# Cross attention through two products of its weights with the memory, with memory keys and values made in half 2 and kept in DRAM

## The chip, the cores and the metric

One Trainium2 chip, eight cores, one sequence of the batch on each; the cores exchange nothing. The metric is the device time of the slowest core in microseconds. The kernel before takes 1017.49 us (median of three runs, 1017.09 to 1018.23).

## What is computed

One decoder layer on x of 2048 tokens by 1024 features and a memory `mem` of 256 tokens by 1024. It is built of a sliding-window attention (8 heads of 64) beside a gated linear recurrence (4 heads of 128, chunks of 64), their joint projection `w_out`, a cross attention on the memory, a SwiGLU and a last norm. What the change is about:

```python
hq = rms_norm(x, norm_xattn[l])
mn = rms_norm(mem, norm_mem[l])
xq = (hq @ w_xq[l]).reshape(B, S, X_HEADS, X_HEAD_DIM)      # 4 heads of 256
xk, xv = jnp.split(mn @ w_xkv[l], 2, axis=-1)
xs = einsum('bqhd,bkhd->bhqk', xq, xk) * (X_HEAD_DIM ** -0.5)
xp = softmax(xs, axis=-1)
xo = einsum('bhqk,bkhd->bqhd', xp, xv).reshape(B, S, D_MODEL)
x = x + xo @ w_xo[l]
```

Per head the scores are hq (Wq Kᵀ) and the output is xp (V Wo), so the two products in brackets can be made once for all tokens: A is 1024 by 256 per head, B is 256 by 1024 per head.

## The kernel before, in words

**Order of the work.** The five engines' programs are written out by hand (`pe_program`, `act_program`, `dve_program`, `pool_program`, `sp_program`), tied by counted semaphores; each engine runs its list in order. Tokens go in four groups of 512. `half(hi)`, run for hi = 0 to 7, does half a group of attention (two blocks of 128 tokens), two heads of recurrence of one group, and other work in ten places between them: `slots(hi)` lists it (the qkv projections of the next group in odd halves, `wout` of an earlier group in halves 4, 6 and 7, the heads' value projections `hv`; in half 2 all but the two `hv` are empty). After half 7 comes a **tail**: the last two heads (14, 15) of the recurrence, with keys (`xk`, 8 projections of 256 columns) and values (`xv`, 4 of 512 columns by 8 matmuls) of the memory between their parts. Then the **loop** over 16 items (group g, head h of the cross attention): per item two query projections `xq` for the next item (16 matmuls of 512 columns), `x_scores` (4), two `x_fill` (8 each: `wout(3, ·)` while g = 0, else `xo(g - 1, ·)`, L478), and `x_av` (2 for the softmax sums, 4 for the output). After items 1, 3, 6, 9 and 13 (`XSUMS`) follow 8 matmuls that sum squares for a norm, and DVE normalises in item 2, 5, 8, 10 and 14 (`XNORM`, `scaled`, L1248). Then xo(3, ·), the feed-forward part and the last norm, which the change leaves alone.

**Buffers.** Projections, `wout` and `xo` take PSUM banks 0 to 2 in turn (`P.dense`); PE waits until the bank's last result was taken out, by ACT (`copy_out`, L938) or by DVE (`add_x`, L1318, L1327). Weights lie in 22 slots of W, one unit of 128 by 1024 bf16 each, loaded from f32 by POOL (`load`, L1629): POOL waits in its own program for the slot to be free, and every later step of POOL waits behind that. Slots 0 to 15 hold the recurrence's weights, slots 16 to 21 are a ring of six (`RINGPOS`). In `half`, POOL first loads the first six ring units, then makes the scaled states of the last half's two heads (`hg_states`, L1651: one step behind each of DVE's `hg_rec`, L1354; PE's `hg_O` needs them) and two carries (L1659), loads the rest, and then gates the new heads (`hg_gate`, L1636, L1641). The squares of the loop's norms are POOL's too (`squares`, L1710), those of the halves ACT's (`half_squares`, L914). SP issues all other transfers in order.

**The steps named later.** `norm_root` (L904, L907) turns sums into 1/rms on ACT; `tables` (L1275 on) makes the rotary angles on DVE; `hg_SS` (L575) sums squares of a head; `swa_mask` (L1392) is DVE's mask in the attention; the exponentials of the cross attention are at L1187, their scaling by 1/sum at L1545.

```python
def x_fill(n, k):
    g, h = ITEMS[n]
    if g == 0:
        wout(3, 2 * h + k)
    else:
        xo(g - 1, 2 * h + k)
```

Of the kernel before, what the change touches and what calls it, by code (L numbers as in the profile page):

```python
# [266 lines left out]
XQSLOT = [8, 9, 10, 11, 6, 7, 4, 5]  # L267


def slot_of(key):  # L270
# [7 lines left out]
    if kind == "xk":  # L278
        return 6 + key[1]
    if kind == "xv":  # L280
        return key[1]
    if kind == "xq":
        return XQSLOT[key[1]]
    if kind in ("wout", "xo"):
        return 12 + key[-1]
    return (4 + key[1]) % NSLOT
# [1642 lines left out]
```

## Time and profile before

| | |
|---|---|
| median of three runs | 1017.49 us |
| the profiled execution's own time | 1018.32 us |
| its span on the slowest core (7) | 1017.3 us |
| spans of the eight cores | 1013.4 to 1017.3 us |
| mean granted TensorE clock, eight cores | 0.977 to 0.979 of full speed |
| PE busy | 958.3 us (94%) |
| DVE, ACT, POOL busy | 481.0, 407.1, 233.0 us |
| chain that ended last: share of PE | 86% |

The profile is of one execution, taken on its slowest core. A busy PE is an instruction in flight; matmuls overlap, so their number times their mean duration is more than the busy time. A stage's length is read from windows of the span, an engine's order of work from its timeline, and the idle time in square brackets stands with what ended it.

### The profile page before, as it was taken

The numbers are of one execution on the slowest core, as the hardware profiler recorded it, in microseconds if no ns is written. First come the engines' busy times: TensorE is split into PE (matmuls) and PEld (weight loads), VectorE is DVE, ScalarE is ACT, GpSimd is POOL, SyncE is SP. The second block draws the span as 40 slices with busy tenths as digits, with TensorE's granted clock in tenths as the row PEclk, the third lists the DMA queues.
The fourth block names the chain that finished last, engine by engine and source line by source line (L and its number), as shares of the span: only waits on it lengthen the run. The fifth ranks groups of instructions, "written<-read, shape, count | busy, mean of one in ns | idle before, by whom it ended". The sixth has DMA issues, their size and how long they took to land.

```text
span 1017.3 us, 17406 instructions; the slowest of 8 cores (1013.4 to 1017.3 us)
## 1 busy us (share of the span) xinstructions
PE 958.3 (94%) x5270; PEld 461.1 (45%) x5270; DVE 481.0 (47%) x836; ACT 407.1 (40%) x741; POOL 233.0 (23%) x379
## 2 busy tenths in 40 slices
PE   2987979999999998999999999999999999999996
PEld 0544445455454543444444444444444444444444
DVE  3256578588568555446455221233211243211367
ACT  4375877887787642333345111100111100111243
POOL 5042244345346264332122100000000100000000
PEclk9977979999999998999999999999999999999998
DMA  8991033443646685100074522222122321000026
GB/s 171 179 222 26 16 63 107 78 74 107 148 77 102 129 135 94 21 1 1 1 113 66 92 41 42 42 37 35 26 38 42 43 45 28 1 1 1 1 97 234
DMA packets 40071, 70.70 MB, mean 69 GB/s; under 512 B 3888, under 2 KB 9776, under 8 KB 39984
## 3 DMA queue, kind: packets, MB, share of 16 engines
q0 software_dynamic: 25488, 45.82, 28.7%
q1 hardware_dynamic: 14496, 23.76, 7.3%
q8 instruction: 49, 0.80, 0.3%
q14 instruction: 38, 0.31, 0.1%
HBM read 106.33 MB, written 8.39 MB: 113 GB/s over the span
## 4 chain that ended last, share of the span: by engine, by line
PE 86%; DVE 6%; issue 4%; ACT 3%; DMA 1%; SPq 1%; POOL 0%; DVEq 0%; ACTq 0%; POOLq 0%
PE PS L872 30%; PE PS L478 20%; PE PS L424 16%; PE PS L842 4%; PE PS L437 4%; PE PS L400 2%; PE PS L731 1%; PE PS L751 1%; DVE H L1248 1%; PE PS L609 1%; DMA T<-pos 1%; DVE X L1609 1%; DVE PT L1392 1%; PE PS L591 1%; PE PS L617 1%
## 5 line engine op out<-in xcount | busy, mean ns | idle before, releaser
L872 PE MATMUL PS<-HTF,W 128*128 128x512 bf16 x1408 | 304.9, 379 | 0.7 <-DVE HTF L1248 0.7
L424 PE MATMUL PS<-H,W 128*128 128x512 bf16 x832 | 206.8, 391 | 15.5 <-DVE H L1248 13.9
L872 PEld LDWEIGHTS PS<-HTF,W 128*128 128x128 bf16 x1408 | 137.7, 98 | 167.2 <-issue 1.4
L1213 ACT ACTIVATE GS<-PS 128x512 f32<-128x512 f32 x88 | 52.5, 597 | 345.6 <-PE PS L872 345.5
L1629 POOL DMA_DIRECT2D W<-wu x176 | 94.3, 550 | 413.7 <-PE PS L872 177.7
L1582 DVE TENSOR_TENSOR HID<-PS,GS 128x512 bf16<-128x512 f32 x88 | 60.9, 692 | 232.7 <-PE PS L872 232.2
L424 PEld LDWEIGHTS PS<-H,W 128*128 128x128 bf16 x832 | 79.8, 99 | 117.0 <-issue 36.9
L478 PE MATMUL PS<-HID,W 128*128 128x512 bf16 x480 | 103.9, 379 | 0.0
L1318 DVE TENSOR_TENSOR X<-PS,X 128x512 f32<-128x512 f32 x96 | 66.2, 690 | 74.5 <-PE PS L478 74.5
L478 PEld LDWEIGHTS PS<-HID,W 128*128 128x128 bf16 x480 | 47.0, 98 | 56.6
L1651 POOL TENSOR_SCALAR SGB<-ST,LG 128x128 bf16<-128x128 f32 x112 | 46.4, 414 | 101.6 <-DVE ST L1354 92.5
L478 PE MATMUL PS<-XO,W 128*128 128x512 bf16 x256 | 59.3, 379 | 0.0
L1710 POOL TENSOR_TENSOR NQ<-X 128x512 bf16<-128x512 f32 x40 | 41.1, 1065 | 64.0 <-PE PS L400 46.4
L842 PE MATMUL PS<-HID,W 128*128 128x512 bf16 (+1 forms) x280 | 50.3, 336 | 0.7 <-DVE X L1600 0.6
L1248 DVE SCALAR_TENSOR_TENSOR H<-X,PRM,NR 128x512 bf16<-128x512 f32 x64 | 49.0, 818 | 0.1
L1392 DVE TENSOR_TENSOR PT<-E,CB 128x512 bf16<-128x512 bf16 x62 | 40.1, 671 | 14.3 <-ACT E L1031 9.3
L437 PE MATMUL PS<-W,H 128*128 128x128 bf16 x640 | 44.5, 237 | 0.0
L437 PEld LDWEIGHTS PS<-W,H 128*128 128x128 bf16 x640 | 42.5, 108 | 3.4 <-issue 1.7
L400 PE MATMUL PS<-NQ,CB 128*128 128x512 bf16 (+1 forms) x104 | 29.9, 387 | 14.7 <-DMA CB<-cst 8.9
L478 PEld LDWEIGHTS PS<-XO,W 128*128 128x128 bf16 x256 | 25.0, 98 | 30.2
L1031 ACT ACTIVATE E<-PS 128x512 bf16<-128x512 f32 x62 | 34.2, 595 | 9.2 <-DVE PT L1392 5.6
L842 PEld LDWEIGHTS PS<-HID,W 128*128 128x128 bf16 x280 | 27.0, 98 | 23.0 <-issue 1.3
(131 smaller groups left out, 1025.4 us busy)
## 6 DMA issues: line engine op xcount, KB each, us to landing
W<-wu POOLq DMA_DIRECT2D x160, 256.0 KB, 7.4
X<-xT SPq DMA_DIRECT2D x10, 1024.0 KB, 10.6
yT<-X SPq DMA_DIRECT2D x6, 1024.0 KB, 4.2
W<-wu POOLq DMA_DIRECT2D x16, 224.0 KB, 3.4
X<-xT SPq DMA_DIRECT2D x8, 256.0 KB, 7.3
yT<-X SPq DMA_DIRECT2D x8, 256.0 KB, 2.3
T<-pos SPq DMA_DIRECT2D x4, 256.0 KB, 7.0
MEMX<-memT SPq DMA_DIRECT2D x1, 1024.0 KB, 5.3
```

The lines of the kernel that those rows point to most:

```text
L400: pe.matmul(M.PS[3][:, 0:ncol], lhsT=ONES, rhs=M.NQ[b][:, 0:ncol], start=c == 0, stop=c == 7).then_inc(*T["pe_sum"].tick())
L424: mm = pe.matmul(M.PS[pb][:, :], lhsT=w[:, c * 128:(c + 1) * 128], rhs=h[:, c, :], start=c == 0, stop=c == 7)
L437: mm = pe.matmul(M.PS[pb][:, tt * 128:(tt + 1) * 128], lhsT=h[:, c, tt * 128:(tt + 1) * 128], rhs=w[:, c * 128:(c + 1) * 128], start=c == ...
L478: mm = pe.matmul(M.PS[pb][:, :], lhsT=w[:, c * 128:(c + 1) * 128], rhs=src(c), start=c == 0, stop=c == nk - 1)
L842: mm = pe.matmul(M.PS[pb][:, 0:n], lhsT=w[:, c * 128:(c + 1) * 128], rhs=M.HID[:, c, g * G + t0:g * G + t0 + n], start=c == 0, stop=c == l ...
L872: mm = pe.matmul(M.PS[pb][:, :], lhsT=w[:, c * 128:(c + 1) * 128], rhs=M.HTF[g][:, c, :], start=c == 0, stop=c == 7)
L1213: act.activation(out=M.GS[pair % 2][:, :], in_=M.PS[pa][:, :], func=AF.Silu).then_inc(*T["act_gate"].tick())
L1248: dve.scalar_tensor_tensor(out=dst[:, c, 0:ncol], in0=src[:, c, 0:ncol], scalar=M.PRM[:, col:col + 1], in1=M.NR[:, 0:ncol], op0=ALU.mult, ...
L1318: dve.tensor_tensor(out=M.X[g][:, m, :], in0=M.PS[pb][:, :], in1=M.X[g][:, m, :], op=ALU.add).then_inc(*T["dve_x"].tick(key))
L1392: dve.tensor_tensor(out=M.PT[idx][:, :].rearrange("p (a b) -> p a b", a=4), in0=M.E[idx % 2][:, :].rearrange("p (a b) -> p a b", a=4), in1 ...
L1582: dve.tensor_tensor(out=M.HID[:, jj, g * G:(g + 1) * G], in0=M.PS[pa + 1][:, :], in1=M.GS[pair % 2][:, :], op=ALU.mult).then_inc(*T["dve_m ...
L1629: pool.dma_start(out=M.W[:, s, 0:n], in_=M.wu[unit_of(key), :, 0:n]).then_inc(*T["w%d" % s].tick())
```

## The change

Keys and values of the memory are made in half 2 (`kv`, 16 units, two to a place), their squares, sums and norm in half 1, and both are written to DRAM (`kvs`). Group 0 of x gives up its place meanwhile (MEMX, KV, MN and MQ lie in X[0]) and is loaded again before `wout(0, 0)`, which moves from half 3 to half 4, as `wout(1, 0)` moves from 5 to 6. In half 7 `xa` makes the product A per head into slots `ASLOT`, with four of the eight `wout(2, ·)` pushed into the tail; in the tail `xb` makes B into `BSLOT`. `xq` and `x_av`'s output matmuls are gone: `x_scores` has 16 matmuls, `x_den` 2, and DVE scales the exponentials themselves. Weights wq and wo are stored in other layouts; POOL's order of loads is rewritten, and its first weight load waits for chunk 6 of x instead of 3. The norm of group 1 of x moves ahead of the scans in half 1, and that of group 0 for the cross attention from the tail to half 7.

Cut to its core (waits on slots, `act`'s mirror of `xb`, and PE's dispatch are left out):

```diff
+    M.KV = at("KV", O_X, [128, 16, MEM], BF16)
+    M.MN = at("MN", O_X + 8192, [128, 8, MEM], BF16)
+    M.MQ = at("MQ", O_X + 12288, [128, 8, MEM], BF16)
+    M.XVT = at("XVT", O_MIX, [128, 8, MEM], BF16)
...
-SUMS = {1: ("n1", 1), 2: ("n1", 2), 4: ("n1", 3), 7: ("mem", 0), 8: ("n2", 0)}
+SUMS = {1: ("n1", 1), 2: ("n1", 2), 4: ("n1", 3), 7: ("n2", 0)}
...
     if hi == 7:
-        return v + [("wout", 2, m) for m in range(8)]
-    if hi in (0, 2):
+        return v + [("xa", h) for h in range(4)] + [("wout", 2, m) for m in range(4)]
+    if hi == 0:
         return [None, v[0], None, None, None, v[1], None, None, None, None]
+    if hi == 2:
+        kv = [("kv", p) for p in range(8)]
+        return [kv[0], v[0], kv[1], kv[2], kv[3], v[1], kv[4], kv[5], kv[6], kv[7]]
     if k == 0:
-        return [("wout", g - 2, m) for m in range(1, 8)] + v + [None]
+        return [("wout", g - 2, m) for m in range(8)] + v
     q = [(x, g + 1) for x in QKV]
-    return v + q[0:3] + ([("wout", g - 1, 0)] if g >= 1 else [None]) + q[3:7]
+    return v + q[0:3] + [None] + q[3:7]
...
+        if work and work[0] in ("kv", "xa"):
+            lst += [({"kv": "kv", "xa": "xq"}[work[0]], 2 * work[1] + k) for k in range(2)]
+        elif work and work[0] != "hv":
...
+    return lst + [("wout", 2, m) for m in range(4, 8)] + [("xo", u) for u in range(8)] + [("wout", 3, m) for m in range(8)]
...
+ASLOT = [0, 1, 2, 3, 6, 7, 8, 9]
+BSLOT = [4, 5, 10, 11, 12, 13, 14, 15]
...
+    def mem_sums():
+        pe.wait_ge(*T["act_sq"].at("mem"))
+        pe.wait_ge(*PS[3].take(("mem", 0)))
+        for c in range(8):
+            mm = pe.matmul(M.PS[3][:, 0:MEM], lhsT=ONES, rhs=M.MQ[:, c, :], start=c == 0, stop=c == 7)
+        mm.then_inc(*T["pe_sum"].tick())
+        PS[3].fill(("mem", 0), T["pe_sum"])
...
+    def kv(p):
...
+            w = weight(("kv", 2 * p + k))
+            for c in range(8):
+                if p == 0 and k == 0:
+                    pe.wait_ge(*T["dve_h"].at(("mem", c, 0)))
+                if k == 0 and c == 0:
+                    pe.wait_ge(*PS[pb].take(("kv", p)))
+                mm = pe.matmul(M.PS[pb][:, k * MEM:(k + 1) * MEM], lhsT=w[:, c * 128:(c + 1) * 128], rhs=M.MN[:, c, :], start=c == 0, stop=c == 7)
+            mm.then_inc(*T["pe_proj"].tick())
+            done(("kv", 2 * p + k))
...
+    def xa(h):
...
+        w = [weight(("xq", 2 * h + k)) for k in range(2)]
+        for b in range(4):
+            pb = P.dense(("xa", h, b))
+            pe.wait_ge(*PS[pb].take(("xa", h, b)))
+            for cc in range(2):
+                c = 2 * b + cc
+                for k in range(2):
+                    u = 2 * h + k
+                    mm = pe.matmul(M.PS[pb][:, cc * MEM:(cc + 1) * MEM], lhsT=w[k][:, c * 128:(c + 1) * 128],
+                                   rhs=M.W[:, 4 + u // 4, (u % 4) * MEM:(u % 4 + 1) * MEM], start=k == 0, stop=k == 1)
+            mm.then_inc(*T["pe_proj"].tick())
+            PS[pb].fill(("xa", h, b), T["pe_proj"])
+        for k in range(2):
...
+    def xb(h):
...
+        w = [weight(("xo", 2 * h + k)) for k in range(2)]
+        for b in range(4):
+            kt, x = divmod(b, 2)
+            pb = P.dense(("xb", h, b))
+            pe.wait_ge(*PS[pb].take(("xb", h, b)))
+            for k in range(2):
+                mm = pe.matmul(M.PS[pb][:, :], lhsT=M.XVT[:, 2 * h + k, kt * 128:(kt + 1) * 128], rhs=w[k][:, x * 512:(x + 1) * 512], start=k == 0, stop=k == 1)
+            mm.then_inc(*T["pe_proj"].tick())
+            PS[pb].fill(("xb", h, b), T["pe_proj"])
+        for k in range(2):
+            done(("xo", 2 * h + k))
...
+        if hi == 1:
+            mem_sums()
...
+            key = ("xs", n, kt)
+            pb = P.dense(key) if n == 0 else 4 + (2 * n + kt) % 4
+            P.bank[key] = pb
+            for c in range(8):
+                if ("n2", g) not in seen:
+                    pe.wait_ge(*T["dve_h"].at(("n2", c, g)))
+                if c == 0:
+                    pe.wait_ge(*PS[pb].take(key))
+                a0 = h * MEM + kt * 128
+                mm = pe.matmul(M.PS[pb][:, :], lhsT=M.W[:, ASLOT[c], a0:a0 + 128], rhs=M.H1[g % 2][:, c, :], start=c == 0, stop=c == 7)
...
     hg("g", 14)
-    half_sums(8, [0, 1])
-    xk(0)
-    xk(1)
     hg_T(14)
-    xk(2)
-    xk(3)
+    wout(2, 4)
+    wout(2, 5)
     hg_U(14)
     hg_A(14)
-    half_sums(8, [2, 3])
-    xk(4)
-    xk(5)
+    wout(2, 6)
     hg_T(15)
-    half_sums(8, [4, 5])
-    xk(6)
-    xk(7)
+    wout(2, 7)
     hg_A(15)
     hg("g", 15)
-    half_sums(8, [6, 7])
+    x_scores(0)
     hg_U(15)
     hg_O(14)
-    xv(0, 0)
-    xv(0, 1)
+    xb(0)
     hg_O(15)
+    xb(1)
     att_sum(7)
-    xv(1, 0)
...
     hg_SS(15)
-    xq(0, 0)
-    xq(0, 1)
+    xb(3)
     for n in range(NIT):
         if n + 1 < NIT:
-            xq(n + 1, 0)
-        x_scores(n)
-        if n + 1 < NIT:
-            xq(n + 1, 1)
+            x_scores(n + 1)
         x_fill(n, 0)
-        x_av(n)
+        x_den(n)
         x_fill(n, 1)
...
+    def xa_copy(h):
+        for b in (0, 2):
+            s = ASLOT[2 * b]
+            if h == 0:
+                for k in range(2):
+                    act.wait_ge(*P.w[s + k].take("a", held(s + k)))
+            pb = P.bank["xa", h, b]
+            act.wait_ge(*PS[pb].full(("xa", h, b)))
+            act.copy(out=M.W[:, s:s + 2, h * MEM:(h + 1) * MEM], in_=M.PS[pb][:, :].rearrange("p (a b) -> p a b", a=2)).then_inc(*T["act_copy"].tick(("xa", h, b)))
+            PS[pb].back(("xa", h, b), T["act_copy"])
...
+    def mem_squares(ks):
+        act.wait_ge(*T["in_mem"].at(0))
+        for k in ks:
+            act.activation(out=M.MQ[:, 2 * k:2 * k + 2, :], in_=M.MEMX[:, 2 * k:2 * k + 2, :], func=AF.Square).then_inc(*T["act_sq"].tick("mem"))
...
             half_squares(hi, [6, 7])
             att_sq(hi - 1)
             hg_silu("g", d)
+        if hi == 1:
+            norm_root(*SUMS[hi])
         if hi % 2 == 1 and hi < 7:
             sin_tables(hi // 2 + 1)
         if hi > 0:
@@ -1096,7 +1167,7 @@
         slot(hi, 1)
         if hi > 0:
...
+            mem_squares(range(2))
...
+            mem_squares(range(2, 4))
...
+        if hi == 1:
+            norm_root("mem", 0)
...
+    def evict(dst, key, src=None):
+        pb = P.bank[key]
+        dve.wait_ge(*PS[pb].full(key))
+        dve.tensor_copy(out=dst, in_=M.PS[pb][:, :] if src is None else src(M.PS[pb])).then_inc(*T["dve_copy"].tick(key))
+        PS[pb].back(key, T["dve_copy"])
...
-            dve.wait_ge(*PS[6 + dc].full(("xav", n)))
-            dve.tensor_tensor(out=M.XO[g % 2][:, 2 * h + dc, :], in0=M.PS[6 + dc][:, :], in1=M.DEN[:, :], op=ALU.mult).then_inc(*T["dve_mix"].tick(("xo", g, 2 * h + dc)))
-            PS[6 + dc].back(("xav", n), T["dve_mix"])
+        for kt in range(2):
+            dve.wait_ge(*P.xe[2 * (n % 2) + kt].full(n))
+            dve.tensor_tensor(out=M.XO[g % 2][:, 2 * h + kt, :], in0=M.XE[n % 2][kt][:, :], in1=M.DEN[:, :], op=ALU.mult).then_inc(*T["dve_mix"].tick(("xo", g, 2 * h + kt)))
+            P.xe[2 * (n % 2) + kt].back(n, T["dve_mix"])
...
+        if hi == 1:
+            half_norm(hi, ALL)
...
+        if hi == 1:
+            scaled("mem", 0, ALL, M.MEMX, M.MN, MEM)
...
-        for key in lst[6:]:
+        for key in lst[6:10]:
             load(key)
         hg_gate(a)
+        for key in lst[10:14]:
+            load(key)
         hg_gate(b)
+        for key in lst[14:]:
+            load(key)
...
-    pool.wait_ge(*T["in_x03"].at(0))
+    pool.wait_ge(*T["in_x06"].at(0))
...
+    for m in range(4, 8):
+        load(("wout", 2, m))
     hg_states(14)
+    for u in range(2):
+        load(("xo", u))
     hg_states(15)
-    for m in range(4):
-        load(("xq", m))
-    for m in range(8):
+    for u in range(2, 8):
+        load(("xo", u))
+    for m in range(6):
         load(("wout", 3, m))
-        if m % 2 == 1 and m < 5:
-            for k in (m + 3, m + 4):
-                load(("xq", k), "mn" if k >= 6 else None)
     def squares(tag, g, name, after=None):
...
+    for m in range(6, 8):
+        load(("wout", 3, m))
     squares("n2", 2, "wout")
-    for m in range(8):
-        load(("xo", m))
     squares("n2", 3, "wout")
+    for v in range(6):
+        load(("ffn", v))
     squares("n3", 0, "xo")
     squares("n3", 1, "xo")
-    for v in range(len(FFN_UNITS)):
-        load(("ffn", v), "nq" if v in (16, 17) else "xkv" if 18 <= v < 22 else None)
+    for v in range(6, len(FFN_UNITS)):
...
+    sp.wait_ge(*T["dve_h"].at(("n1", 7, 0)))
+    sp.dma_start(out=M.MEMX[:, :, :], in_=M.mv[:, :, :]).then_inc(*T["in_mem"].tick(0))
...
+    for p in (6, 7):
+        sp.wait_ge(*T["act_copy" if p % 2 == 0 else "dve_copy"].at(("kv", p)))
+    sp.dma_start(out=M.kvs[:, :], in_=M.KV[:, :, :].rearrange("p a b -> p (a b)")).then_inc(*T["out_kv"].tick(0))
+    sp.wait_ge(*T["out_kv"].at(0))
+    for k in range(2):
+        x_load("0r", 0, 0, k)
...
+    for s in (4, 5):
+        sp.wait_ge(*P.w[s].take("xk", held(s)))
+    sp.dma_start(out=M.W[:, 4:6, :], in_=M.kvs[:, 0:2048].rearrange("p (a b) -> p a b", a=2)).then_inc(*T["in_xk"].tick(0))
...
+    sp.wait_ge(*P.att[0].take("xv", 2))
+    sp.dma_start(out=M.XVT[:, :, :].rearrange("p a b -> p (a b)"), in_=M.kvs[:, 2048:4096]).then_inc(*T["in_xv"].tick(0))
```

## Rows read from the trace of the kernel before

**Rows 1.** The page: busy time, share of the span and instructions of each engine.

```profile
PE 958.3 (94%) x5270; PEld 461.1 (45%) x5270; DVE 481.0 (47%) x836; ACT 407.1 (40%) x741; POOL 233.0 (23%) x379
```

**Rows 2.** Windows: length; PE, PEld, DVE, ACT, POOL busy; granted clock; DMA share, GB/s.

```profile
62.40:112.40 50.00, 43.90 (x291) 22.43 (x291) 30.18 (x58) 36.08 (x70) 13.52 (x21) 0.86 0.37 75
112.40:148.10 35.70, 28.71 (x210) 15.69 (x209) 25.47 (x46) 29.61 (x54) 15.43 (x26) 0.86 0.17 34
188.00:224.40 36.40, 35.80 (x267) 18.39 (x266) 27.93 (x53) 30.20 (x57) 16.53 (x28) 1.00 0.31 53
296.60:336.10 39.50, 37.29 (x279) 19.33 (x277) 29.47 (x54) 30.83 (x62) 19.70 (x35) 1.00 0.69 111
336.10:368.15 32.05, 28.85 (x204) 16.76 (x203) 20.53 (x46) 19.65 (x36) 14.82 (x32) 1.00 0.61 113
368.15:523.23 155.08, 152.33 (x690) 68.04 (x689) 78.09 (x117) 50.09 (x89) 50.46 (x58) 0.98 0.25 41
```

**Rows 3.** The chain that ended last: start, duration, what, count.

```profile
338.41 1.75 PE PS L693 x16
...
708.99 96.69 PE PS L872 x448
```

**Rows 4.** Timelines of the first 24 us, POOL, ACT and DVE.

```profile
11.33 11.89 POOL L1629 DMA_DIRECT2D W<-wu  x22 [9.10 <-DMA X<-xT]
...
10.86 1.88 ACT L914 ACTIVATE NQ<-X 128x512 bf16<-128x512 f32 x3 [0.48 <-DMA X<-xT]
15.18 1.26 ACT L914 ACTIVATE NQ<-X 128x512 bf16<-128x512 f32 x2 [2.44 <-DMA X<-xT]
...
17.24 0.43 DVE L1275 CAST T<-T 128x512 f32<-128x512 int32 x1 [12.07 <-DMA T<-pos]
...
22.35 5.39 DVE L1248 SCALAR_TENSOR_TENSOR H<-X,PRM,NR 128x512 bf16<-128x512 f32 x8
```

**Rows 5.** Timelines at the end of half 1, ACT and PE.

```profile
109.14 0.60 ACT L904 ACTIVATE RO<-PS 128x512 f32<-128x512 f32 x1
...
107.69 0.38 PE L575 MATMUL PS<-KD,CB 128*128 128x512 bf16 x1
```

**Rows 6.** PE's timeline where group 1 of the queries begins, then two later items.

```profile
399.74 0.38 PE L424 MATMUL PS<-H,W 128*128 128x512 bf16 x1 [1.48 <-DVE H L1248]
...
404.42 3.56 PE L424 MATMUL PS<-H,W 128*128 128x512 bf16 x8
...
414.29 1.89 PE L424 MATMUL PS<-H,W 128*128 128x512 bf16 x8
```

**Rows 7.** POOL and PE in half 4, and landing times of six weight loads issued together.

```profile
207.16 0.37 POOL L1659 TENSOR_SCALAR SGC<-SC,EB 128x128 bf16<-128x128 f32 x1 [2.34 <-PE PS L564]
...
211.57 1.04 PE L478 MATMUL PS<-ATT,W 128*128 128x512 bf16 x4
...
DMA to landing us min/median/max: 5.5/7.2/9.1
```

**Rows 8.** Groups by shape: DVE's and ACT's evictions of 512 columns.

```profile
L1525 DVE CAST XQ<-PS 128x512 bf16<-128x512 f32 x16 | 11.1, 691 | 54.3 <-PE PS L424 54.3
...
L938 ACT CAST XQ<-PS 128x512 bf16<-128x512 f32 x16 | 9.4, 585 | 36.7 <-PE PS L424 36.7
```

**Rows 9.** DVE's timeline in half 7: two masks.

```profile
320.57 5.42 DVE L1392 TENSOR_TENSOR PT<-E,CB 128x512 bf16<-128x512 bf16 x2 [0.44 <-ACT E L1031]
```

**Rows 10.** Timelines of DVE and POOL: the last states, the loads behind them.

```profile
353.10 0.35 DVE L1354 SCALAR_TENSOR_TENSOR ST<-SC,EB,PS 128x128 f32<-128x128 f32 x1 [1.87 <-PE PS L532]
...
357.02 0.37 POOL L1651 TENSOR_SCALAR SGB<-ST,LG 128x128 bf16<-128x128 f32 x1 [0.19 <-DVE ST L1354]
357.50 3.23 POOL L1629 DMA_DIRECT2D W<-wu  x6
```

**Rows 11.** DVE's normalising beside POOL's squares, item 2.

```profile
L1248 DVE SCALAR_TENSOR_TENSOR H<-X,PRM,NR x8: 735/743/1524, 393.2 to 401.4; 128x512 bf16<-128x512 f32 x8
...
386.80 8.47 POOL L1710 TENSOR_TENSOR NQ<-X 128x512 bf16<-128x512 f32 x8 [9.86 <-PE PS L400]
```

More of the change, by code:

```diff
@@ L277, in slot_of, with held @@
         return RINGPOS[key]
[L278 to L286, printed above, removed]
+    return (RING0 + key[1]) % NSLOT
+def held(s):
+    return ("hg", {v: k for k, v in KIND.items()}[s // 2 % 4], 2 * (s // 8) + s % 2)
 def unit_of(key):
@@ new lines, in xo @@
+    def xo(g, m):
+        key = ("xo", g, m)
+        pb = P.dense(key)
+        if g == 0 and m == 0:
+            for h in range(4):
+                pe.wait_ge(*T["act_copy"].at(("xb", h, 2)))
+                pe.wait_ge(*T["dve_copy"].at(("xb", h, 3)))
+        for c in range(8):
+            if m == 0:
+                pe.wait_ge(*T["dve_mix"].at(("xo", g, c)))
+            if c == 0:
+                pe.wait_ge(*PS[pb].take(key))
+            mm = pe.matmul(M.PS[pb][:, :], lhsT=M.W[:, BSLOT[c], m * 128:(m + 1) * 128], rhs=M.XO[g % 2][:, c, :], start=c == 0, stop=c == 7)
+        mm.then_inc(*T["pe_proj"].tick(key))
+        PS[pb].fill(key, T["pe_proj"])
@@ L497, in xo @@
         if m == 7:
             P.xo[g % 2].back(g, T["pe_proj"])
+            if g == NGRP - 1:
+                for b in BSLOT:
+                    P.w[b].back("b", T["pe_proj"])
     def slot(hi, s):
@@ L505, in slot @@
             wout(*work[1:])
+        elif work and work[0] == "kv":
+            kv(work[1])
+        elif work and work[0] == "xa":
+            xa(work[1])
         elif work:
@@ L683, in half @@
         slot(hi, 9)
-    def xk(m):
-        w = weight(("xk", m))
-        pb = P.dense(("xk", m))
-        for c in range(8):
-            if m == 0:
-                pe.wait_ge(*T["dve_h"].at(("mem", c, 0)))
-            if c == 0:
-                pe.wait_ge(*PS[pb].take(("xk", m)))
-            mm = pe.matmul(M.PS[pb][:, 0:MEM], lhsT=w[:, c * 128:(c + 1) * 128], rhs=M.MN[:, c, :], start=c == 0, stop=c == 7)
-        mm.then_inc(*T["pe_proj"].tick(("xk", m)))
-        PS[pb].fill(("xk", m), T["pe_proj"])
-        done(("xk", m))
@@ L698, in xv @@
-    def xv(hf, tt):
-        pb = P.dense(("xv", hf, tt))
-        pe.wait_ge(*PS[pb].take(("xv", hf, tt)))
-        for c in range(8):
-            w = weight(("xv", hf * 4 + c // 2))
-            mm = pe.matmul(M.PS[pb][:, :], lhsT=M.MN[:, c, tt * 128:(tt + 1) * 128], rhs=w[:, (c % 2) * 512:(c % 2 + 1) * 512],
-                           start=c == 0, stop=c == 7)
-        mm.then_inc(*T["pe_proj"].tick(("xv", hf, tt)))
-        PS[pb].fill(("xv", hf, tt), T["pe_proj"])
-        if tt == 1:
-            for j in range(4):
-                done(("xv", hf * 4 + j))
-        if hf == 1 and tt == 1:
-            P.w[4].back("mn", T["pe_proj"])
-            P.w[5].back("mn", T["pe_proj"])
@@ L740, in x_av, with x_den @@
+            seen.add(("n2", g))
+            mm.then_inc(*T["pe_proj"].tick(key))
+            PS[pb].fill(key, T["pe_proj"])
+        if h == 3:
+            P.h1[g % 2].back(("n2", g), T["pe_proj"])
+        if n == NIT - 1:
+            for a in ASLOT:
+                P.w[a].back("a", T["pe_proj"])
+    def x_den(n):
         pe.wait_ge(*PS[3].take(("xd", n)))
@@ L1098, in half @@
             hg_o2(d)
-        if hi in SUMS:
+        if hi in SUMS and hi != 1:
             norm_root(*SUMS[hi])
@@ L1423, in slot @@
             wout(*work[1:])
+        elif work and work[0] == "kv":
+            kv_copy(work[1])
+        elif work and work[0] == "xa":
+            xa_copy(work[1])
     def slot_rope(hi, s):
@@ L1503, in dve_program @@
         half(hi)
+    wout(2, 4)
+    wout(2, 5)
     hg_am(14)
     hg_rec(14, 0, 8)
+    wout(2, 6)
+    wout(2, 7)
     hg_am(15)
@@ L1511, in dve_program @@
     hg_og(14)
[L1512 to L1513 removed]
+    xb_copy(0)
     hg_og(15)
+    xb_copy(1)
     for hh in range(4):
         att_scale(7, hh)
[L1517 removed]
+    xb_copy(2)
     hg_out(14)
+    xb_copy(3)
     hg_out(15)
[L1521 to L1527 removed]
     def x_fill(n, k):
@@ L1669, in half @@
             hg_states(d)
-        if hi == 7:
-            for m in range(6):
-                load(("xk", m))
         if hi > 0:
```

232 lines of the change are left out of this document (90 added, 142 removed).

## The prediction

> **What bounds the kernel now.** I read the page first: PE is busy for 958.3 of 1017.3 us [rows 1], so matmuls set most of the time, and 59 us of idle and half-speed stretches set the rest. Then windows, one per stage [rows 2], to see which is which. Half 2 (112.4 to 148.1) has PE busy for 28.7 of 35.7 us at a granted clock of 0.86; half 4 does the same attention and recurrence plus seven `wout` places in 36.4 us, 35.8 of them busy at clock 1.00. So half 2 has room: a place filled there costs almost nothing. Half 1 is also slack (43.9 of 50.0 us), half 7 and the tail are nearly full on PE, and the loop of items (368.15 to 523.23) is PE-bound: 152.3 of 155.1 us. Prices of a matmul come from the chain that ended last: 448 of 512 columns in 96.69 us are 0.216 us each, 16 of 256 columns in 1.75 us are 0.109 us each [rows 3]. The rest comes from timelines where the change adds or moves a wait.
>
> **The matmuls.** Gone: 256 of `xq` become the 256 of the new scores (no change), the old 64 of scores and 64 of outputs vanish, and the values' 32 become 64 short ones (no change in columns). Added: `xa` is 64 of 256 columns, `xb` 32 of 512. In units of 512 columns: before 32 + 32 + 256 + 64 + 64 = 448, after 64 (`kv`) + 32 + 32 + 256 = 384, so 64 fewer or 13.8 us of PE's time. The softmax sums (2 per item), `wout` and `xo` stay. But 128 leave the loop (16 items x 8 = 27.6 us) and 64 come back in half 2, partly in its idle time. Stage by stage, against the profiled span:
>
> *Start.* POOL's first load now waits for chunk 6 of x. In the trace the loads begin at 11.33, and the last two chunks reach ACT only at 15.18 and the positions reach DVE at 17.24; DVE's tables follow, then the norm at 22.35, and PE waits for that [rows 4]. Without weights in front, chunks 3 to 5, which ACT squared back to back from 10.86, came some 0.7 us apart; at that pace chunk 6 is there at about 13 and the positions at about 14.3. Bounds: 0 (the weights then come late instead) and -4. I take **-2.9**: the k weights are needed only when the norm is there.
>
> *Half 1.* The group-1 norm moves ahead of the scans, but ACT puts two table loads more in front of DVE's `hg_og`, so it gains **-0.5** (bounds -4, the whole wait, and +1). Then the new part: `mem_sums` stands in PE's list behind `hg_SS` of the second head (107.69) and ahead of `swa_av`, and waits for four squares of ACT that stand behind its exponentials and the first root. ACT is full there (its second root begins at 109.14 [rows 5]); two squares go in front of that root's predecessors and two right before it, 4 x 0.53, so they end at about 111.0. PE waits from 108.1: 2.9 us, plus 8 x 0.109 = 0.9. And a gap has a tail: in item 3 PE found gaps of 1.48 us and less, and the next 8 matmuls took 3.56 instead of 1.89 us [rows 6], the clock at its lower level, 1.2 instead of 2.4 GHz; with the four before them that cost 2.5 us. Together **+6.3** (bounds +1, if ACT is earlier than I think, and +8).
>
> *Half 2.* Ten places are full instead of two. Against half 4 (nine) that is 36.4 + 1.75 = 38.2 us, 2.5 more than the 35.7 now. DVE and ACT each evict four banks, at 0.69 and 0.58 us [rows 8]; half 4 has the room (27.9 and 30.2 of 36.4 us busy [rows 2]). But each place eats two weight units and the ring holds six. Units 6 to 9 stand on POOL behind the carry, which in half 4 ran at 207.16, 19.2 us into the half; the fourth place that `kv` takes starts at 211.57, at +23.6. Six loads issued together landed after 5.5 to 9.1 us, the first after 5.5 [rows 7]: units 6 and 7 land at about +25.2 and +26.5, so that place ends some 2.3 us late. Later ones just make it. **+4.8** (bounds +1 and +9).
>
> *Halves 3 to 6.* One `wout` moves from 3 to 4 and from 5 to 6; halves 3 and 5 lose some cover: **+0.5** (0 to +3). The store of keys and values and the reload of group 0 (3 MB with no one waiting) stand on SP ahead of the rotary rows of half 3, which are not ready until some 30 us later: 0.
>
> *Half 7.* `xa` fills a bank every 0.43 us, four per place on three banks, and ACT and DVE take 0.58 and 0.69 us each in the gaps of their own work; ACT also has 8 squares of 512 columns where it had 256. Following the lists, the fourth bank of the first, third and fourth place is late by 1.9, 1.4 and 1.2 us. Against that, the two masks that took 5.42 us beside POOL's gates [rows 9] and held PE for 1.8 us should be shorter, since POOL now has loads between its gates: +4.5 - 1.5 = **+3.0** (bounds 0 and +8).
>
> *Tail.* PE's own work falls from 28.9 us [rows 2] to about 24.6. What is late next is weights: POOL loads units 2 to 7 of `xo` only behind `hg_states(15)`. DVE's chain for head 15 takes from 353.10, when PE's products are there, to POOL's last state at 357.02; the loads behind it went out from 357.50 [rows 10]. In the new order PE gives those products about 15.6 us into the tail, the loads go out at about +21.3, and units 2 and 3 land at +26.8 and +28.1, then one each 1.25 us, while PE is ready for `xb(1)` at +22. A wait of 6 us, then matmuls at the lower clock level: the tail ends at about +36, against 32.05: **+3.9** (bounds -7, all covered, and +8).
>
> *Loop.* 16 x 18 + 15 x 16 + 5 x 8 = 568 matmuls, 122.6 us, against 696 x 0.216 = 150.2 in the 155.1 us now. The 4.9 us in excess are the wait for the norm of group 1 in item 2, when PE had 9.1 us of work as cover. Now an item has 7.3 us, but DVE no longer waits for `xq` before it begins. Its list (8 norms of 0.74, two adds, two products, with the first norms slowed beside POOL's squares [rows 11]) ends 12.9 us after the sums; PE wants the last piece at 9.1. Wait 4.0, clock 2.5: 6.5 us. At the end, xo(3, 0) follows its last products with less between: 1.7 us. 130.8 - 155.1 = **-24.3** (bounds -32 and -18).
>
> Sum: -2.9 - 0.5 + 6.3 + 4.8 + 0.5 + 3.0 + 3.9 - 24.3 = **-9.2 us** on the span of 1017.3. That execution took 1018.32 us in all; the median of the runs is 1017.49, and to that I apply the difference: **1008.3 us**.
>
> **A row against a rule.** The new product of DVE, XE by DEN, reads two SBUF tensors where the old one read PSUM and one. A norm of DVE with two SBUF inputs took 1.52 instead of 0.74 us beside POOL's squares, while in half 7 two masks took 5.42 us together [rows 9, 11]. By the first row I price a held product at 0.8 us more, hidden in DVE's idle time. The Trainium skill, SBUF — State Buffer, § Who interferes with whom, says that such an instruction contends with a GpSimd one that reads SBUF, and that the port pair is a lock held for a whole instruction: then a product waits for one square at most. The first row agrees, the second does not. By the rule my sum stays; by the second row it is the last rival below.
>
> **Rivals.**
> *A, the covers hold.* ACT's squares come in time, loads land early, tail and item 2 lose nothing new: half 1 +0.4, half 2 +2.5, half 7 0, tail -4, loop -30, start -2.9, together -34: **983.5**. For it: PE's lists have work that could slide in. Against it: PE runs in order, and each wait above is at the head of its list. Chance 0.12.
> *B, evictions and weights bound half 7 and the tail.* 16 evictions in half 7 and 16 in the tail beside the recurrence's chain of ACT and DVE; half 7 loses 7, the tail 9 instead of 6.9 together: 9.1 us on top, **1017.4**. The bounds above allow it. Chance 0.13.
> *C, half 2 does not hide the products.* All 64 x 0.216 = 13.8 us of `kv` show, 9 more than I have: **1017.3**, so the gain is only moved. For it: the ring is refilled 10 times in the half. Against it: 7.0 us idle there now. Chance 0.05.
> *D, slower: POOL's squares hold DVE for a whole set.* There are five sets of 8 squares (8.47 us in the second [rows 11]), four of them in the loop. If a product waits a set out, the adds behind it keep PE's three banks; these cover half an item, 3.7 us, so PE loses 4.8 us and 2.5 of clock each time: 4 x 7.3 = 29.2 more, **1037.5**. It decides from 2.3 us lost per set on. For it: the two masks of 5.42 us. Against it: the norm at 1.52. Chance 0.08.
> My forecast keeps 0.62; its own range is 1002 to 1014.
>
> **The numbers.** A measurement of this kernel tells 0.2% (2 us) from no change. The range leaves out D and most of A (0.18 in all): 990 to 1019. Faster: 0.62 + 0.12 and a third of B and C, 0.80. Same: 0.05, out of B and C. Slower: the rest of them and D, 0.15.
>
> **What would show it.** Right: PE's first projection at about 20.4; a gap of about 3 us before `mem_sums`; half 2 of 38 to 41 us with a wait for a weight in its first five places; a gap of some 6 us before `xb(1)`, ended by a DMA; items of 7.3 us. Wrong: no gap before `mem_sums` or `xb(1)` (A), PE waiting for evictions all through half 7 (B), products of XE and DEN of several us (D). A loop over 137 us, or PE's busy time not lower by about 14 us net of clock, would break the sum itself.

## The result, and the profile after

The changed kernel takes 1022.3 us (median of five executions; 1022.4 with a sixth) where the one before takes 1016.8: a ratio of 1.0053, 95% interval 1.0033 to 1.0072. It is slower by half a per cent; forecast were 1008.3 and a range of 990 to 1019. (Comparisons and medians leave out executions in which cores ran long stretches at a lower granted clock than the rest; xo_early, below, had two to eight such cores in each of its seven executions, so that its median, 1037.7 us, is no measure of its edit, and whether the edit brings them on stays open.)

The profiled execution has a span of 1021.2 us, 3.9 more than before. First the page: PE's busy time fell by 10.4 us, from 958.3 [rows 1]. The matmuls did go, but the span did not shrink with them.

```profile
PE 947.9 (93%) x5270; PEld 459.4 (45%) x5270; DVE 498.7 (49%) x840; ACT 410.8 (40%) x731; POOL 237.9 (23%) x379
```

Then windows with the stages of [rows 2] in the same order, with the start ahead of them (length; busy PE, PEld, DVE, ACT, POOL; granted clock; DMA):

```profile
0.00:21.07 21.07, 4.66 (x8) 0.86 (x9) 6.87 (x21) 10.23 (x16) 7.71 (x18) 1.00 0.69 151
59.72:115.04 55.32, 46.53 (x299) 23.73 (x299) 30.82 (x60) 42.23 (x78) 15.42 (x27) 0.84 0.57 125
115.04:158.37 43.33, 39.46 (x337) 25.70 (x336) 31.40 (x59) 33.15 (x62) 21.07 (x36) 0.96 0.59 90
307.61:351.35 43.74, 38.44 (x310) 22.21 (x308) 31.34 (x57) 35.42 (x66) 17.68 (x30) 1.00 0.47 84
351.35:389.09 37.74, 29.25 (x164) 13.22 (x163) 22.18 (x48) 14.46 (x23) 11.95 (x26) 0.86 0.58 115
389.09:527.05 137.96, 129.08 (x569) 56.70 (x569) 83.67 (x102) 45.10 (x76) 53.15 (x54) 0.95 0.18 31
```

The loop gave back 17.1 us (155.1 to 138.0), not 24.3. In it PE has 8.9 us without work and a granted clock of 0.95; the loop of before had 2.8 us and 0.98. PE's timeline shows where (start, duration, line, what; in brackets the idle time ahead and what ended it):

```profile
370.69 3.50 PE L557 MATMUL PS<-W,XVT 128*128 128x512 bf16 x8 [3.15 <-DMA W<-wu]
...
379.08 3.57 PE L557 MATMUL PS<-W,XVT 128*128 128x512 bf16 x8 [4.36 <-DMA W<-wu]
...
399.45 0.59 PE L487 MATMUL PS<-REC,W 128*128 128x512 bf16 x1 [5.24 <-DVE REC L1439]
...
400.68 1.91 PE L487 MATMUL PS<-ATT,W 128*128 128x512 bf16 x4
402.39 1.91 PE L487 MATMUL PS<-REC,W 128*128 128x512 bf16 x4
404.10 4.04 PE L789 MATMUL PS<-H,W 128*128 128x512 bf16 x16
...
424.70 0.38 PE L789 MATMUL PS<-H,W 128*128 128x512 bf16 x1 [2.33 <-DVE H L1294]
```

REC is the gated output of one recurrence head, SG by RO. The first two waits, for weights in the tail, were forecast, as one of some 6 us. The third was not: item 0 waits 5.24 us for the last REC, and the matmuls behind run at half speed (4 in 1.91 us where 4 take 1.03). Item 0 takes 15.0 us instead of 7.3. The timelines of DVE and of POOL at that place say why:

```profile
390.61 8.70 DVE L1439 TENSOR_TENSOR REC<-SG,RO 128x512 bf16<-128x512 f32 x1 [0.62 <-ACT RO L939]
```

```profile
389.67 1.05 POOL L1692 DMA_DIRECT2D W<-wu  x2 [1.51 <-PE PS L557]
390.73 8.01 POOL L1769 TENSOR_TENSOR NQ<-X 128x512 bf16<-128x512 f32 x8
```

A product of 0.68 us lasts 8.70, from 0.12 us before POOL's first square to 0.57 us after its last one. It is so on every core (8.67 to 8.88 us). The other fifteen RECs took 0.68, and before the change all sixteen did. There the last one ended at 367.2, and POOL's squares began at 368.90 (DVE, then POOL, before the change):

```profile
365.95 1.29 DVE L1376 TENSOR_TENSOR REC<-SG,RO 128x512 bf16<-128x512 f32 x2
```

```profile
368.90 8.04 POOL L1710 TENSOR_TENSOR NQ<-X 128x512 bf16<-128x512 f32 x8
```

This is what rival D described, but once, and with another product than the one it named.

### The profile page after: what moved, and what is told of

Read it like the earlier page. It is cut to its first block, busy times and chain, and to the rows that moved or that the text cites. A ratio compares the mean times of both kernels' runs of the same rounds, so it can differ in the third digit from the quotient of the medians.

```text
span 1021.2 us, 17262 instructions; the slowest of 8 cores (1012.8 to 1021.2 us)
## 1 busy us (share of the span) xinstructions
PE 947.9 (93%) x5270; PEld 459.4 (45%) x5270; DVE 498.7 (49%) x840; ACT 410.8 (40%) x731; POOL 237.9 (23%) x379
## 4 chain that ended last, share of the span: by engine, by line
PE 84%; DVE 5%; issue 4%; ACT 3%; DMA 3%; SPq 1%; POOL 0%; ACTq 0%; DVEq 0%; POOLq 0%
PE PS L906 30%; PE PS L487 15%; PE PS L433 11%; PE PS L575 5%; PE PS L789 5%; PE PS L876 4%; PE PS L446 3%; DMA W<-wu 2%; PE PS L409 2%; DVE X L1672 1%; DVE REC L1439 1%; PE PS L697 1%; PE PS L679 1%; DMA T<-pos 1%; PE PS L803 1%
## 5 line engine op out<-in xcount | busy, mean ns | idle before, releaser
L433 PE MATMUL PS<-H,W 128*128 128x512 bf16 x576 | 141.2, 388 | 10.7 <-DVE H L1294 9.1
L487 PEld LDWEIGHTS PS<-HID,W 128*128 128x128 bf16 x480 | 47.0, 98 | 56.6
L789 PE MATMUL PS<-H,W 128*128 128x512 bf16 x256 | 61.4, 391 | 3.6 <-DVE H L1294 3.6
L1769 POOL TENSOR_TENSOR NQ<-X 128x512 bf16<-128x512 f32 x40 | 45.6, 1167 | 56.9 <-PE PS L409 44.3
L1294 DVE SCALAR_TENSOR_TENSOR H<-X,PRM,NR 128x512 bf16<-128x512 f32 x64 | 53.0, 876 | 0.7 <-ACT NR L939 0.6
L1455 DVE TENSOR_TENSOR PT<-E,CB 128x512 bf16<-128x512 bf16 x62 | 37.3, 630 | 12.7 <-ACT E L1061 8.1
L487 PE MATMUL PS<-REC,W 128*128 128x512 bf16 x128 | 34.1, 388 | 5.2 <-DVE REC L1439 5.2
## 6 DMA issues: line engine op xcount, KB each, us to landing
MEMX<-memT SPq DMA_DIRECT2D x1, 1024.0 KB, 36.1
```

Of the source, the lines that this page charges most:

```text
L433: mm = pe.matmul(M.PS[pb][:, :], lhsT=w[:, c * 128:(c + 1) * 128], rhs=h[:, c, :], start=c == 0, stop=c == 7)
L487: mm = pe.matmul(M.PS[pb][:, :], lhsT=w[:, c * 128:(c + 1) * 128], rhs=src(c), start=c == 0, stop=c == nk - 1)
L789: mm = pe.matmul(M.PS[pb][:, :], lhsT=M.W[:, ASLOT[c], a0:a0 + 128], rhs=M.H1[g % 2][:, c, :], start=c == 0, stop=c == 7)
L1294: dve.scalar_tensor_tensor(out=dst[:, c, 0:ncol], in0=src[:, c, 0:ncol], scalar=M.PRM[:, col:col + 1], in1=M.NR[:, 0:ncol], op0=ALU.mult, ...
```

## The experiments

The first four start from the changed kernel, the later ones from the kernel that their heading names. Times are medians, ratios (with their 95% intervals) are to the kernel before on the same chip. Experiments 1, 2 and 4 ran on one chip, 5 to 8 on a second, 3, 9 and 10 on a third, so kernels of different chips are best compared by their ratios. Lengths of stages are medians of the eight cores of the profiled execution; "the front stretch" is the one from head 14's first transposes to the start of item 1.

**1. Squares behind the last REC (rec_first).**

```diff
     pool.wait_ge(*T["dve_mix"].at(("att", 3, 3)))
+    pool.wait_ge(*T["dve_mix"].at(("rec", 15)))
     squares("n2", 1, "wout", ...)
```

> The changed kernel with one more wait: POOL begins its first set of eight squares only when DVE has made the last REC. Theory (the held product): in the changed kernel the product SG by RO of head 15 begins at 390.61, POOL's eight squares begin at 390.73 and end at 398.74, and the product ends at 399.31, 8.70 us instead of 0.68; PE waits 5.24 us for it and the 22 matmuls behind take 2.7 us too long. With the wait the product takes 0.68 us on every core, PE's wait for REC is gone, the squares end some 0.6 us later, and the time falls by 7 to 8 us, from 1022.4 to about 1014.7, ratio to the kernel before 0.997 to 0.999. Rival (the chain of head 15 is simply late): the product is late for its own inputs and the squares are beside it by chance; then PE still waits 4 us or more for REC and the time stays within 2 us of 1022.4. Second rival (gap only moved): the time comes back at the wait for the norm of group 1, which grows from 3.6 us to about 9; the time stays at 1021 or more.

```profile
391.16 0.69 DVE L1439 TENSOR_TENSOR REC<-SG,RO 128x512 bf16<-128x512 f32 x1 [0.72 <-ACT RO L939]
```

1015.1 us, 0.9977 (0.9968 to 0.9987). All RECs take 0.68 to 0.69 us and PE no longer waits for one. The front stretch fell from 49.7 to 42.1 us; the one from item 1 to item 4, with the wait for the norm of group 1, stayed (32.9 and 32.2). Theory held, both rivals fell. This one wait turns the change from slower (1.0053) into a little faster (0.9977).

**2. The form of the product (rec_stt).**

```diff
+        if i == 15:
+            dve.scalar_tensor_tensor(out=M.REC[g % 2][:, hd, :], in0=M.SG[j][:, :], scalar=1.0,
+                                     in1=M.RO[j][:, :], op0=ALU.mult, op1=ALU.mult).then_inc(*t.tick(("rec", i)))
+        else:
             dve.tensor_tensor(out=M.REC[g % 2][:, hd, :], in0=M.SG[j][:, :], in1=M.RO[j][:, :], op=ALU.mult)...
```

> The changed kernel with the product SG by RO of head 15 written as the two-step form of the same instruction family (multiply by 1.0, then by RO), at the same place, still against POOL's eight squares. It tells what in the held product makes it wait. In the changed kernel norms of this form with the same f32 operands took 1.2 to 1.5 us beside such squares. If the form decides, the product takes 1.4 us instead of 8.70, PE's wait of 5.24 us is gone, and the time falls by 5 to 8 us. If it is that POOL's eight squares here run with nothing between them to wait for, the form changes nothing: 8.7 us again, and 1022.

```profile
391.75 8.71 DVE L1440 SCALAR_TENSOR_TENSOR REC<-SG,RO 128x512 bf16<-128x512 f32 x1 [0.62 <-ACT RO L939]
```

1022.1 us (one execution), and 8.69 to 8.74 us for this product on the eight cores: held the same. The form doesn't decide.

**3. A gap behind the second square (gap_two).**

```diff
         for c in range(8):
+            if c == 2 and (tag, g) == ("n2", 1):
+                pool.wait_ge(*T["dve_mix"].at(("rec", 15)))
```

> The changed kernel with one wait put into POOL's first set of eight squares: behind the second square POOL waits until DVE has made the last REC. Nothing else; the product and the squares start as before, 0.12 us apart. It tells what ends the hold. If DVE waits until POOL's run of back-to-back instructions has a gap, REC is released when the second square ends: it takes 2.1 + 0.6 = 2.7 us instead of 8.70, PE's wait for REC (5.24 us) is gone, the other six squares follow, and the time falls by 7 to 8 us to about 1015. If the two engines took turns, or if REC were late for another reason, the duration of REC would not go by where the gap is: 8.7 us again, or 1.6.

DVE, then POOL:

```profile
392.07 2.74 DVE L1439 TENSOR_TENSOR REC<-SG,RO 128x512 bf16<-128x512 f32 x1 [0.62 <-ACT RO L939]
```

```profile
392.20 2.05 POOL L1771 TENSOR_TENSOR NQ<-X 128x512 bf16<-128x512 f32 x2
395.08 3.03 POOL L1771 TENSOR_TENSOR NQ<-X 128x512 bf16<-128x512 f32 x3 [0.82 <-DVE REC L1439]
```

2.69 to 2.75 us on all eight cores, where 2.7 was expected; the kernel takes 1015.5 us (one execution). With 1 and 2 this settles the cause of item 0's loss: the product is ready, and it waits until POOL's unbroken run of instructions ends.

**4. Weights of the tail (xo_early), and both (rec_xo).**

```diff
-    hg_states(14)
     for u in range(2):
         load(("xo", u))
+    hg_states(14)
+    for u in range(2, 6):
+        load(("xo", u))
     hg_states(15)
-    for u in range(2, 8):
+    for u in range(6, 8):
         load(("xo", u))
```

> The changed kernel with POOL's loads of the eight units for the values' product moved: two ahead of the gates of head 14, four between the gates of heads 14 and 15, two behind. Nothing else. Theory (weights bound the tail): PE's waits of 3.15 us before the first group of eight and 4.36 us before the second, both ended by a weight's landing, go, and with them about 4 us of matmuls at the lower clock level. In their place the second half of head 15's outputs waits about 2 us for POOL's gates. The tail, 37.7 us, falls to 28 to 31; whether the last product REC is still held by POOL's squares depends on the race between them, and the squares now wait for less, so I expect it held: time 1013 to 1016, ratio 0.997 to 1.000. Rival (the recurrence's chain bounds the tail): the waits before the two groups go, but PE waits as long for the outputs, the roots or REC; the time falls by less than 3 us.

Read here are cores 0 to 3 of the profiled execution, whose granted clock stayed at 0.977 to 0.982: their spans are 1007.8 to 1013.0 us, and those of the same cores in the changed kernel were 1013.4 to 1019.9. The two waits for weights are gone, a wait of 2.0 us for head 15's states has come, as expected, and REC is held as before (8.69 to 8.71). The forecast of the time, 1013 to 1016, stays untested.

> Both edits together: POOL's first squares wait for the last REC, and the loads for the values' product are issued earlier. Theory: the two losses are independent, so the gains add: 7.5 us from the held product and 7 to 9 us from the weights, from 1022.4 to 1006 to 1008.5, ratio 0.989 to 0.992. Rival (they overlap, what is late is REC): no more than the better of the two alone, 1013 to 1015. With both gone the prediction's total of 1008.3 would come about, by other terms than the prediction's.

1007.2 us (four executions; 1007.8 with a fifth), 0.9905 (0.9890 to 0.9920): the two gains add, as expected. The front stretch takes 36.1 us, against 49.7 in the changed kernel. What is left in the tail is small and has other causes (slowest core): 0.78 us for XVT's reload, 1.26 for the chain of states of head 15, 0.68 for a root.

**5. The memory's sums (mem_late), on top of rec_xo.** PE's list is shown; ACT's `norm_root("mem", 0)` moves behind its slot 9 in the same way.

```diff
-        if hi == 1:
-            mem_sums()
         swa_av(n1)
         slot(hi, 8)
         slot(hi, 9)
+        if hi == 1:
+            mem_sums()
```

> On top of rec_xo (1007.8 us): the eight matmuls for the memory's sums stand at the end of half 1 on PE, behind the last output of the attention and two query units, and ACT's root behind its last copies. Theory (the wait in half 1 cost what the prediction gave it): in the changed kernel PE waits 3.03 us before these matmuls and runs them, and the eight behind, at half the granted clock; half 1 takes 53.2 us against 48.3. With the squares ready in time the wait goes, half 1 takes 49 to 50 us and the time falls by 3.5 to 5 us, to about 1003.5. Rival (DVE's chain takes the place): DVE's eight norms of the memory end later than the products of half 2's first head are ready, the recurrence's states come late, and half 2 gives back 2 to 4 us.

1004.5 us, 0.9865 (0.9835 to 0.9895), 2.7 less than rec_xo; the two intervals just overlap, and it is the stages that show the gain. Half 1 fell from 53.6 to 48.7 us: the prediction's wait was there and cost 4.9. Half 2 gave back 1.8 (42.0 to 43.7). Of that 0.6 to 0.8 us is a new wait on every core ahead of head 2's outer products, ended by ACT's copy and not by DVE's norms, as the rival had it; PE's waits for weights grew by about 0.4 (2.4 to 2.8 us, mean of the cores); the rest was not taken apart.

**6. Loads of units 6 and 7 ahead of the carries (kv_load), on top of rec_xo.**

```diff
+        if hi == 2:
+            for key in lst[6:8]:
+                load(key)
         if hi > 0:
             hg_carry(c)
             hg_carry(d)
-        for key in lst[6:10]:
+        for key in lst[8 if hi == 2 else 6:10]:
```

> On top of rec_xo: in half 2 POOL issues the loads of key and value units 6 and 7 ahead of the two carries instead of behind them. In the changed kernel PE waits 2.25 and 0.60 us for them at 140.95 and 142.59. Theory (the queue position of the loads costs): they go out 2.5 to 4 us earlier, both waits go, half 2 falls from about 42 to 39 or 40 us, the time by 2 to 3.5 us, to about 1005. Rival (ring and bandwidth): the places behind are then bound by their own units, which have the same six slots, and half 2 falls by less than 1 us.

1008.3 us, 0.9907 (0.9887 to 0.9926): no gain, half 2 42.2 us. The waits for units 6 and 7 are gone on all eight cores, so the queue position did cause them; but PE then waits for later units, on the slowest core 1.06, 0.91 and 3.09 us. The rival holds: the wait moves to the units behind. That it is the six slots and not the loads' own pace that bounds them was argued, not tested.

**7. The norm of group 1 an item earlier (norm_early), on top of rec_xo.**

```diff
-XSUMS = {1: ("n2", 1), 3: ("n2", 2), 6: ("n2", 3), 9: ("n3", 0), 13: ("n3", 1)}
-XNORM = {2: ("n2", 1), 5: ("n2", 2), 8: ("n2", 3), 10: ("n3", 0), 14: ("n3", 1)}
+XSUMS = {0: ("n2", 1), 3: ("n2", 2), 6: ("n2", 3), 9: ("n3", 0), 13: ("n3", 1)}
+XNORM = {1: ("n2", 1), 5: ("n2", 2), 8: ("n2", 3), 10: ("n3", 0), 14: ("n3", 1)}
```

> On top of rec_xo: the sums and the norm of group 1 come one item earlier in the loop (sums behind item 0, norms in item 1). In the changed kernel PE waits 0.27, 2.33, 0.29 and 0.68 us for pieces of this norm in item 3 and runs ten matmuls behind at the lower clock level, some 6.8 us in all. Theory: the norm is early by a whole item of 7.3 us, the waits go, the stretch from item 1 to item 4 falls from 32.3 to 25.5 us, the time by 6 to 7 us, to about 1001. Rival (POOL's squares come too late for it): the sums then wait for the first set of squares, which starts only behind the last REC, and PE waits 2 to 6 us there.

1005.6 us, 0.9873 (0.9848 to 0.9898). The stretch from item 1 to item 4 fell from 32.3 to 24.6 us, 7.7, but 4.5 came back in the front stretch (36.1 to 40.6). Of these 1.7 are the eight matmuls of the sums (8 x 0.216), which moved there; the rest is PE overtaking POOL's squares, as the rival said, and matmuls at the lower clock level behind it:

```profile
393.55 0.38 PE L409 MATMUL PS<-NQ,CB 128*128 128x512 bf16 x1 [1.07 <-POOL NQ L1771]
395.00 0.59 PE L409 MATMUL PS<-NQ,CB 128*128 128x512 bf16 x1 [1.07 <-POOL NQ L1771]
```

**8. Edits 5 to 7 and places of half 7 in turn (all_five).**

```diff
-        return v + [("xa", h) for h in range(4)] + [("wout", 2, m) for m in range(4)]
+        return v + [x for h in range(4) for x in (("xa", h), ("wout", 2, h))]
```

> On top of rec_xo, the three edits together and a fourth: in half 7 the four places of the queries' product and the four of the output projection take turns, instead of four of one and then four of the other. Theory: in the changed kernel PE waits 1.47, 0.99, 1.84 and 0.83 us for evictions in half 7, 5.1 us; between two such places there is now a place that fills one bank only, so 3 to 4 us of it go (half 7 from 43.7 to about 40). The four gains add: 4.3 + 2.7 + 6.5 + 3.5 = 17 us, from 1007.8 to about 991 (988 to 994), ratio 0.972 to 0.977. Rival: each gap closed uncovers the next wait, above all in half 2, where less time passes between units; then 995 to 999.

1005.1 us, 0.9874 (0.9856 to 0.9892): a miss, and above the rival's 995 to 999 too. Half 7 rose from 44.6 to 50.3 us. In this order POOL issues a load, makes two gates and issues two more loads in one run, and a norm of DVE starts just ahead of the gates (DVE, POOL, PE):

```profile
332.15 6.10 DVE L1294 SCALAR_TENSOR_TENSOR H<-X,PRM,NR 128x512 bf16<-128x512 f32 x2
```

```profile
332.52 1.28 POOL L1699 TENSOR_TENSOR KT<-TH,EN 128x512 bf16<-128x512 f32 x1
333.76 1.26 POOL L1704 TENSOR_TENSOR QT<-SQ,LG 128x512 bf16<-128x512 f32 x1
334.96 1.12 POOL L1692 DMA_DIRECT2D W<-wu  x2
```

```profile
339.00 0.60 PE L537 MATMUL PS<-W 128*128 128x256 bf16 x4 [3.12 <-DVE X L1390]
```

Two norms take 6.10 instead of 1.40 us (the first of them 4.43, until 0.5 us behind the two loads), DVE's next eviction is late and PE waits 3.12 us for it. That is half of the loss; the rest was not taken apart.

**9. Two squares early (sq_split), on top of mem_late with norm_early's edit.**

```diff
     for u in range(6, 8):
         load(("xo", u))
+    squares("n2", 1, "wout", n1_free, range(2))
     for m in range(6):
         load(("wout", 3, m))
...
-    squares("n2", 1, "wout", ...)
+    squares("n2", 1, "wout", n1_free, range(2, 8))
```

> On top of mem_late (1004.5 us): the sums and the norm of group 1 one item earlier, as in norm_early, and the first two of POOL's eight squares made before the loads for the output projection, so that six are left behind the last REC. In norm_early the stretch of items 2 to 4 fell from 32.3 to 23.7 us, but the stretch before it rose from 35.7 to 41.6, since PE came to the sums while the squares ran (two waits of 1.07 us seen, one more of 0.9 between rows, and matmuls at the lower clock level behind them). Theory: two squares fewer are 2 us earlier, PE waits less than 0.5 us, both stretches are short: 35 to 37 and 23.7, and the time falls by 7 to 9 us, to 996 to 998, ratio 0.978 to 0.981. Rival: the lower clock level comes all the same with a gap of a few tenths, and the time is 999 to 1001.

998.8 us, 0.9822 (0.9809 to 0.9835): the fastest kernel here with wout_back, 1.8% below the one before. The gain on mem_late is less than the 7 to 9 us expected, 4.4 by the ratios (5.6 by the medians). The stretch from item 1 to item 4 fell by 7.3 us to 25.0, but the front stretch rose by 3.5 to 39.2, 1.7 of it the sums themselves (8 x 0.216), which have no part in the forecast of 35 to 37. Neither account is right in full: the rival's slower matmuls do not come. Eight sums run without a gap, and the norm's last pieces still come 0.61 and 0.29 us late:

```profile
385.98 1.89 PE L409 MATMUL PS<-NQ,CB 128*128 128x512 bf16 x8
...
404.58 0.38 PE L789 MATMUL PS<-H,W 128*128 128x512 bf16 x1 [0.61 <-DVE H L1294]
405.25 2.10 PE L789 MATMUL PS<-H,W 128*128 128x512 bf16 x9 [0.29 <-DVE H L1294]
```

**10. One place back to half 5 (wout_back), on top of sq_split.**

```diff
+    if hi == 6:
+        return [("wout", g - 2, m) for m in range(1, 8)] + v + [None]
...
-    return v + q[0:3] + [None] + q[3:7]
+    return v + q[0:3] + [("wout", 1, 0) if hi == 5 else None] + q[3:7]
```

> On top of sq_split: one place of the output projection goes back from half 6 to half 5, where it was before the change. The prediction gave halves 3 to 6 0.5 us; in the trace they take 2.5 us more (38.2 + 36.4 + 38.2 + 34.1 before, 37.9 + 38.2 + 37.7 + 35.6 after): the halves that gave their place away, 3 and 5, became 0.3 and 0.5 us shorter, those that took it 1.8 and 1.5 longer. Theory (a place in an odd half is covered by waits of its own): half 6 falls by 1.5, half 5 rises by 0.5, the time falls by 1 us, about what can be told. Rival: no change, or the odd half loses more because it is late for something else now.

998.6 us, 0.9814 (0.9801 to 0.9827): no difference from sq_split can be told. Half 6 fell by 1.8 and half 5 rose by 0.5 us, about as expected, and half 7 took 1.0 more.

## Why the prediction was wrong

Terms by marks on core 7, PE's timeline before and after (us; the first matmul of each stage, half 2 and halves 3 to 6 by their first transposes):

| stage | forecast | measured |
|---|---|---|
| start | -2.9 | -2.3 |
| halves 0 and 1 (norm moved, sums; half 1 alone +5.3) | +5.8 | +4.9 |
| half 2 | +4.8 | +6.0 |
| halves 3 to 6 | +0.5 | +2.4 |
| half 7 | +3.0 | +4.3 |
| tail | +3.9 | +5.7 |
| loop | -24.3 | -17.1 |
| span | -9.2 | +3.9 |

**The step that failed** is the loop's sum, with 7.2 of the 13.1 us. It added 122.6 of matmuls, 6.5 for the norm of group 1 and 1.7 at xo(3, 0). The norm cost 6.7 us (16 matmuls of item 3 in 10.16 instead of 3.46), and the 1.7 came behind the loop's end as two waits of 0.9 together. What was missing is 7.7 us at item 0: the wait for REC and the slow matmuls behind it, a term that the sum put at nothing. The prediction weighed two rows against each other, the norm at 1.52 us and the masks at 5.42 [rows 9, 11], and let the first decide. Both were true: a row of the trace of before that showed a hold over four gates had been priced as if a product could wait for one instruction at most. And it asked the question only of the new product XE by DEN. That one did as forecast (32 of them, none over 1.53 us). The change moved something else: with the tail reordered, REC of head 15 came to stand beside the first set of squares, and the 1.7 us that lay between them were gone. No term of the sum had the first set of squares in it.

On the rule that the prediction weighed, the Trainium skill, SBUF — State Buffer, § Who interferes with whom, says that the pair is an exclusive lock and that the order of issue decides who blocks. The trace does not agree here, and the measurement decides: by the start times DVE's product came first, by 0.12 us, and yet it was the one held, over eight instructions of POOL and not one; the first square took 1.06 us, as if undisturbed.

**Terms right in mechanism and mis-sized**: the start (PE's first projection at 21.07, forecast 20.4). Half 1: a gap of 3.03 us ahead of `mem_sums`, forecast 2.9; mem_late confirms it by taking it away. Half 2: the wait stood where it was forecast, 2.25 and 0.60 us, with more small ones behind. PE, on core 7:

```profile
108.13 1.86 PE L506 MATMUL PS<-MQ,CB 128*128 128x256 bf16 x8 [3.03 <-ACT MQ L1125]
...
140.95 1.03 PE L520 MATMUL PS<-MN,W 128*128 128x256 bf16 x8 [2.25 <-DMA W<-wu]
142.59 1.87 PE L520 MATMUL PS<-MN,W 128*128 128x256 bf16 x8 [0.60 <-DMA W<-wu]
```

kv_load shows that the queue position caused this wait, as the sum had assumed, but that half 2 is no shorter without it: "later ones just make it" was the wrong part. Halves 3 to 6: halves 3 and 5 became only 0.3 and 0.5 us shorter without their place, while 4 and 6 became 1.8 and 1.5 longer; "lose some cover" should have been two full places, 2 x 1.7, less the 0.8 that halves 3 and 5 give back. Half 7: evictions made PE wait 5.1 us in four places, forecast 4.5 in three, and the 1.5 us of relief from shorter masks did not come in full (half 7 +4.3, forecast +3.0). With the tail, these six rows of the table miss by 5.9 us together, all but one in the same direction.

**The tail** came near its sum (+5.7, forecast +3.9) partly by luck: one gap of 6 us before `xb(1)` was forecast, two came (3.15 before `xb(0)` and 4.36 before `xb(1)`), since units 0 and 1 also stand behind POOL's states, those of head 14, and landed 8 us after their issue. rec_xo against rec_first shows what both were worth: 7.3 us by the ratios (0.9977 to 0.9905).

Rival B's total (1017.4) and D's (1037.5) lie on either side of the result; B's mechanism is in the measured terms in part (half 7 and the tail 10.0 together, against 6.9), D's happened once in place of four times. A and C fell: every wait that A left out was there, and half 2 cost 6.0 of C's 13.8.

## What to carry to other kernels

When a change moves work of DVE and POOL in time, list which instruction of DVE with two inputs in SBUF comes to stand at the head of each unbroken run of POOL, not only the new ones, and price it, as the worse of two cases, at the length of the whole run; not every such instruction is held (below). One wait that puts POOL's run behind that instruction made POOL start under a microsecond later and gave back about 7 us here. And a chain of terms that each assume a cover to hold should carry the sum of their misses: six small ones made 5.9 us. When work is moved earlier, as in norm_early and sq_split, its own matmuls belong to the sum of the stretch that takes it.
